# A two-tile feed-forward group with gate and up in one PSUM bank, and the sample tile's second norm moved ahead of tiles 14 and 15

## The chip, the cores and the metric

The kernel runs on all 8 cores of one Trainium2 chip. Each core takes one prompt of 2048 rows and 64 rows of the sample batch; no core waits for another. The metric is device time in microseconds, of the slowest core.

## What is computed

One encoder layer in five steps. The change touches the feed-forward step and the norm ahead of it:

```python
x = x + _rmsnorm(mix, g_mix_post)
h = _rmsnorm(x, g_ffn_pre)
f = (jax.nn.silu(h @ w_ffn_gate) * (h @ w_ffn_up)) @ w_ffn_down
x = x + _rmsnorm(f, g_ffn_post)
return x + jax.nn.sigmoid(x @ w_ple_gate) * (pe @ w_ple)
```

The model width is 1024, the feed-forward width 2816, and p has 256 columns. Ahead of this stand a norm, the input projection, banded attention, multi-scale pooling and the output projection, which the change leaves alone.

## The kernel before

A core's rows are 16 prompt tiles of 128 rows (0 to 15) and one sample tile of 64 rows (16). Every engine's program is written out by hand in one order, with semaphores between them; a `PsumCounts` object hands out the eight PSUM banks of 512 f32 columns and tells each new user what the last one has to have finished. After attention, x1 (the residual stream) lies in DRAM (`sc_x`), and the feed-forward part runs over `GROUPS = ((0, 1, 2), (3, 4, 5), (6, 7, 8), (9, 10, 11), (12, 13), (14, 15, 16))`, which are called groups 0 to 5. Group 4 has two tiles, 256 columns; group 5 has 320.

For each group, TensorE goes over 22 chunks of 128 feed-forward columns (`gate_up`, L617 to L638): eight matmuls for gate (L630) and eight for up (L637), each of 8 contraction blocks, moving operand `hT2`, the group's normed rows transposed. ScalarE makes silu of the gate bank into the one buffer `sg` (L963) and VectorE multiplies it with the up bank into `actT` (L1299). From group 1 on, gate and up have a bank each, (0, 1) for even chunks and (2, 3) for odd ones:

```python
gbank, ubank = (0, 1) if c % 2 == 0 else (2, 3)
```

The gate bank is free again when silu has read it, the up bank when `actT` is written. After the 22 chunks come the down projections of the group's tiles (`down`, L653), two halves of 22 matmuls a tile into two banks, in the order of `down_order` (L307), which also places the next group's norms.

Among the chunks stand steps for the tiles of the group before, "PLE" below: `ple_cast` on ScalarE (L1013, x2b), two DMA transposes on SP's queue (pT at L1675, x2T at L1679), `ple_rows` on TensorE (L718, L728), tanh (L1029), `ple_add` on VectorE (L1345, L1349) and the store of the result, y. In group 4, `ple_rows` of tiles 9, 10 and 11 come after chunks 6, 12 and 18. SP's queue takes for each tile: transposes, y store, then the load of x1 for three tiles on (`xs_load`, L1660), which waits until the y store has left the same buffer.

The second norm of the next group's tiles is made in the same stretch: GpSimd loads x1 into the one buffer `xn[0]` (`x1_load`, L1541), ScalarE squares and sums it (`row_squares`, L868), GpSimd makes the root (L1478, L1481) and the normed rows `hb` (L1534, two buffers, in turn), and then SP transposes them by DMA into `hT2` (L1668) for tiles 3 to 15, and VectorE multiplies by the norm's weights (L1143). Tile 16 goes another way: TensorE transposes `hb` into bank 6 (`norm_transposes`, L436) between the down projections of tiles 12 and 13, and VectorE copies it out (L1160). GpSimd first issues the loads of p rows (`p_load`, L1549) for the tiles two ahead of the three PLE tiles, each of which waits until the pT transpose has read the buffer, and then goes through the norms:

```python
for t in before:
    p_load(t + 2)
for t in after:
    norm_rows("n2", t)
    if t < 16 and t + 1 not in X1_SP:
        x1_load(t + 1)
```

ScalarE squares the first two tiles after chunks 15 and 18, and the third after chunk 21. For group 5 the order is 14, 15, 16.

Of the kernel before, what the change touches and what calls it, by code (L numbers as in the profile page):

```python
# [93 lines left out]
def build_program():  # L94
# [213 lines left out]
    def down_order(g):  # L308

        tiles, after = GROUPS[g], list(GROUPS[g + 1] if g < 5 else ())  # L310
# [14 lines left out]
    PT_AT[1], PR_AT[1] = {5 * t + 5: t for t in range(3)}, {5 * t + 8: t for t in range(3)}  # L325

# [28 lines left out]
    with contextlib.ExitStack() as stack:  # L355
# [62 lines left out]
        def hb_read(n):  # L418

            if n - 17 in N2_DMA:  # L420
                return hT_landed(n - 17)
            key = ("n1", n) if n < 17 else ("n2", n - 17)
            return full[P.bank(key)], P.filled(key)
# [4 lines left out]
        def tensor(pe):  # L428
            def norm_transposes(kind, t, bank):
                n = t if kind == "n1" else 17 + t  # L430
                rows = rows_of(t)
                for s, v in P.take((kind, t), bank, (d_hT[kind], t + 1)):
                    pe.wait_ge(s, v)
# [415 lines left out]
        def scalar(act):  # L849
# [3 lines left out]
            def row_squares(kind, t):  # L853
                rows = rows_of(t)
                n = t if kind == "n1" else 17 + t
                c = stat(kind, t)
# [6 lines left out]
                else:  # L863
                    src = xn[0]
                    act.wait_ge(*((ld_x1, 16 * (X1_SP.index(t) + 1)) if t in X1_SP else (ld_x1g, 16 * (t - 3 - len([u for u in X1_SP if u < t]) + 1))))
# [267 lines left out]
        def vector(dve):  # L1133
# [158 lines left out]
            def times_up(g, c):  # L1292
                n = GN[g]
                uk = ("u", g, c)
                dve.wait_ge(a_sg, act_done(g, c))
# [3 lines left out]
                dve.tensor_tensor(out=actT[:, c, 0:n], in0=PF[P.bank(uk)][:, 0:n], in1=sg[:, 0:n], op=ALU.mult).then_inc(d_act, 1)  # L1299
# [165 lines left out]
        def gpsimd(pool):  # L1465
# [3 lines left out]
            def rstd(kind, t):  # L1469
                rows = rows_of(t)  # L1470
                c = stat(kind, t)
# [4 lines left out]
                else:  # L1476
                    pool.wait_ge(a_sq[kind], t + 1)
                    pool.tensor_scalar(out=stats[0:rows, c + 2:c + 3], in0=stats[0:rows, c:c + 1], scalar1=EPS, scalar2=None,  # L1478
                                       op0=ALU.add).then_inc(g_ep[kind], 1)
                pool.wait_ge(g_ep[kind], t + 1)  # L1480
# [44 lines left out]
            def norm_rows(kind, t):  # L1525
                rows = rows_of(t)
                n = t if kind == "n1" else 17 + t
                c = stat(kind, t)
                src = xn[0]
                rstd(kind, t)  # L1530
                pool.wait_ge(g_rs[kind], t + 1)
# [99 lines left out]
        def sync(sp):  # L1631
# [30 lines left out]
            def norm_transposes(t):  # L1662
                g = [g for g in range(6) if t in GROUPS[g]][0]
                a = 128 * GROUPS[g].index(t)
                sp.wait_ge(*hb_done(17 + t))
                last = ("u", g - 1, NFC - 1)
                sp.wait_ge(full[P.bank(last)], P.filled(last))
                sp.dma_start(out=hT2[:, :, a:a + 128], in_=hb[(17 + t) % 2][:], transpose=True).then_inc(ld_hT[t % 2], 16)  # L1668
# [138 lines left out]
```

## Time and profile before

| what | value |
|---|---|
| median of 3 runs | 810.45 us (809.85 to 811.3) |
| the profiled execution's own time | 814.87 us |
| its span, slowest core (core 3) | 813.1 us |
| spans of the 8 cores | 802.9 to 813.1 us |
| TensorE busy | 771.6 us (95%) |
| VectorE, ScalarE, GpSimd busy | 341.8, 288.0, 212.5 us |
| mean DMA rate of the core | 103 GB/s |
| chain that ended last | TensorE 63%, DMA 5% |

The span runs from a core's first to its last instruction. The profiled execution's time is 1.8 us above the span. Times within the trace are microseconds from the span's start; matmuls are pipelined, so that a row's duration reaches a little into the next row, and the distance between the starts of two rows is the time that one took.

### The profile page before, as it was taken

How to read it: one execution, taken by the hardware profiler on the slowest of the kernel's cores; microseconds unless marked ns; L12 is line 12 of the kernel's file. 1: busy time of each engine (PE TensorE's matmuls, PEld its weight loads, DVE VectorE, ACT ScalarE, POOL GpSimd, SP SyncE). 2: the span in 40 equal slices, each digit the busy share in tenths (PEclk: the TensorE clock that was granted, in tenths of full speed). 3: DMA queues.
4: the chain of work that ended last, by engine and by line, in shares of the span. 5: the costliest groups of instructions: out<-in, count | busy, mean ns of one | idle time of the engine just before them, and what ended most of it. 6: DMA issues, size and time to landing. Idle time of an engine off the chain costs nothing.

```text
span 813.1 us, 12960 instructions; the slowest of 8 cores (802.9 to 813.1 us)
## 1 busy us (share of the span) xinstructions
PE 771.6 (95%) x5020; PEld 462.8 (57%) x5020; DVE 341.8 (42%) x751; ACT 288.0 (35%) x736; POOL 212.5 (26%) x280
## 2 busy tenths in 40 slices
PE   4879999999999999999999999999999999899997
PEld 3657667666555554555545555455555775466643
DVE  3474788677764421522332331333213332332125
ACT  2275778777542231222212222122221231122133
POOL 2274676665721124100320013000111003200010
PEclk9888999999999999999999999999999999999999
DMA  9895539329799997924520234103330245122001
GB/s 194 199 172 110 134 103 196 112 78 177 133 208 193 177 179 138 181 49 105 131 53 17 71 98 104 43 17 98 97 83 1 43 106 127 16 62 55 1 2 64
DMA packets 68221, 83.86 MB, mean 103 GB/s; under 512 B 36344, under 2 KB 50042, under 8 KB 68161
## 3 DMA queue, kind: packets, MB, share of 16 engines
q0 software_dynamic: 21808, 32.02, 25.2%
q1 hardware_dynamic: 45729, 50.28, 21.8%
q10 hardware_dynamic: 624, 0.75, 0.4%
q8 instruction: 40, 0.66, 0.3%
q14 instruction: 20, 0.16, 0.1%
HBM read 83.34 MB, written 17.66 MB: 124 GB/s over the span
## 4 chain that ended last, share of the span: by engine, by line
PE 63%; DMA 5%; DVE 2%; POOL 2%; issue 1%; ACT 1%; SPq 0%; ACTq 0%; POOLq 0%; DVEq 0%
PE PS L630 17%; PE PS L637 17%; PE PS L653 17%; PE PS L728 6%; DMA xn<-sc_x 3%; PE PS L612 3%; PE PS L718 2%; POOL hb L1534 1%; DMA hT<-hb 1%; DMA y_p<-xn 1%; DMA pT<-pbf 0%; DVE PS L1345 0%; ACT hb L868 0%; POOL stats L1481 0%; DMA x2T<-x2b 0%
## 5 line engine op out<-in xcount | busy, mean ns | idle before, releaser
L630 PE MATMUL PS<-hT,wg 128*128 128x384 bf16 (+2 forms) x1056 | 179.3, 313 | 4.0 <-ACT sg L963 2.0
L637 PE MATMUL PS<-hT,wu 128*128 128x384 bf16 (+2 forms) x1056 | 179.2, 313 | 0.8 <-DVE actT L1299 0.8
L630 PEld LDWEIGHTS PS<-hT,wg 128*128 128x128 bf16 x1056 | 102.3, 98 | 61.5 <-issue 2.9
L637 PEld LDWEIGHTS PS<-hT,wu 128*128 128x128 bf16 x1056 | 103.2, 98 | 55.2 <-DVE actT L1299 1.0
L1299 DVE TENSOR_TENSOR actT<-PS,sg 128x384 bf16<-128x384 f32 (+2 forms) x116 | 60.2, 519 | 153.5 <-PE PS L637 142.8
L963 ACT ACTIVATE sg<-PS 128x384 f32<-128x384 f32 (+2 forms) x116 | 53.0, 457 | 149.5 <-PE PS L630 119.0
L1478 POOL TENSOR_SCALAR stats<-stats 128x1 f32<-128x1 f32 (+1 forms) x50 | 12.8, 256 | 239.0 <-ACT hb L868 101.8
L1522 POOL TENSOR_TENSOR Pn<-Sb,stats 128x768 bf16<-128x768 f32 (+3 forms) x36 | 47.3, 1315 | 75.3 <-DVE stats L1258 65.9
L451 PE MATMUL PS<-hT,wA 128*128 128x256 bf16 (+1 forms) x504 | 66.7, 288 | 0.0
L653 PE MATMUL PS<-wd_b,actT 128*128 128x512 bf16 (+1 forms) x272 | 64.6, 381 | 0.0
L653 PE MATMUL PS<-wd_c,actT 128*128 128x512 bf16 (+1 forms) x272 | 63.4, 379 | 0.0
L941 ACT ACTIVATE Sb<-Sb,stats 128x193 f32<-128x193 f32 (+3 forms) x132 | 57.7, 444 | 14.6 <-DVE stats L1244 11.5
L1549 POOL DMA_DIRECT2D pbf<-p_p x16 | 9.0, 565 | 203.9 <-DMA pT<-pbf 203.9
L1308 DVE SCALAR_TENSOR_TENSOR PS<-PS,stats,gb 128x1024 f32<-128x1024 f32 x16 | 20.7, 1291 | 92.8 <-POOL stats L1481 92.8
L728 PE MATMUL PS<-wpg,x2T 128*128 128x512 bf16 x256 | 57.9, 379 | 0.3 <-DMA x2T<-x2b 0.3
L451 PEld LDWEIGHTS PS<-hT,wA 128*128 128x128 bf16 x504 | 50.8, 102 | 9.2 <-issue 0.2
L653 PE MATMUL PS<-wd_a,actT 128*128 128x512 bf16 (+1 forms) x204 | 50.9, 387 | 0.0
L973 ACT ACTIVATE x2b<-PS 128x1024 bf16<-128x1024 f32 x14 | 14.3, 1023 | 94.0 <-PE PS L653 83.3
L1345 DVE SCALAR_TENSOR_TENSOR PS<-sig_x,PS 128x1024 f32<-128x1024 f32 x14 | 17.2, 1230 | 69.1 <-ACT sig_x L1029 69.1
L653 PEld LDWEIGHTS PS<-wd_b,actT 128*128 128x128 bf16 (+1 forms) x272 | 27.0, 99 | 32.4 <-issue 1.1
L653 PEld LDWEIGHTS PS<-wd_c,actT 128*128 128x128 bf16 (+1 forms) x272 | 26.8, 99 | 31.9
L728 PEld LDWEIGHTS PS<-wpg,x2T 128*128 128x128 bf16 x256 | 24.9, 98 | 30.9 <-DMA x2T<-x2b 1.2
(179 smaller groups left out, 983.4 us busy)
## 6 DMA issues: line engine op xcount, KB each, us to landing
xn<-sc_x SPq DMA_DIRECT2D x13, 512.0 KB, 3.7
xn<-sc_x POOLq DMA_DIRECT2D x11, 512.0 KB, 4.5
y_p<-xn SPq DMA_DIRECT2D x11, 512.0 KB, 2.6
xe<-x_p SPq DMA_DIRECT2D x8, 512.0 KB, 6.3
xn<-x_p SPq DMA_DIRECT2D x8, 512.0 KB, 7.4
wg<-w_gate POOLq DMA_DIRECT2D x4, 1024.0 KB, 13.1
wu<-w_up POOLq DMA_DIRECT2D x4, 1024.0 KB, 19.0
sc_x<-xe SPq DMA_DIRECT2D x8, 512.0 KB, 5.7
```

Source lines behind the costliest of these rows:

```text
L451: m = pe.matmul(PF[bank][:, j * n:(j + 1) * n], wA[:, k, wc:wc + 128], hT[s % 2][:, k, 0:n], start=(k == 0), stop=(k == 7))
L612: m = pe.matmul(PF[bank][0:b_ - a, :], src[:, j % 4, a:b_], wo[:, j, hf * 512:(hf + 1) * 512], start=(j == 0), stop=(j == 7))
L630: m = pe.matmul(PF[gbank][:, 0:n], wg[blk][:, k, cc:cc + 128], hT2[:, k, 0:n], start=(k == 0), stop=(k == 7))
L637: m = pe.matmul(PF[ubank][:, 0:n], wu[blk][:, k, cc:cc + 128], hT2[:, k, 0:n], start=(k == 0), stop=(k == 7))
L653: m = pe.matmul(PF[bank + hf][0:rows, :], actT[:, c, j * 128:j * 128 + rows], wd(c)[:, hf * 512:(hf + 1) * 512], start=(c == 0), stop=(c = ...
L728: m = pe.matmul(PF[4 + hf][0:rows, :], x2T[:, k, 0:rows], wpg[:, k, hf * 512:(hf + 1) * 512], start=(k == 0), stop=(k == 7))
L941: act.activation(out=Sb[a % 2][:, pi, 0:1 + nk], in_=Sb[a % 2][:, pi, 0:1 + nk], func=AF.Exp, bias=stats[:, c0 + pi:c0 + pi + 1], scale=1. ...
L963: act.activation(out=sg[:, 0:GN[g]], in_=PF[b][:, 0:GN[g]], func=AF.Silu).then_inc(a_sg, 1)
L1299: dve.tensor_tensor(out=actT[:, c, 0:n], in0=PF[P.bank(uk)][:, 0:n], in1=sg[:, 0:n], op=ALU.mult).then_inc(d_act, 1)
L1308: dve.scalar_tensor_tensor(out=pq[0:rows, :], in0=pq[0:rows, :], scalar=stats[0:rows, c + 4:c + 5], in1=gb[0:rows, :], op0=ALU.mult, op1=A ...
L1345: dve.scalar_tensor_tensor(out=PQ[3][0:rows, :], in0=sig(t)[0:rows, :], scalar=1.0, in1=PQ[3][0:rows, :], op0=ALU.add, op1=ALU.mult).then_ ...
L1522: pool.tensor_tensor(out=Pn[a % 2][:, 0:np_, k0:k0 + nk], in0=Sb[a % 2][:, 0:np_, 1:1 + nk], in1=stats[:, c0 + 8:c0 + 8 + np_].unsqueeze(2 ...
```

## The change

In group 4 chunk c takes one bank, c mod 4: gate goes to its columns 0 to 255 and up to 256 to 511, and the bank's semaphore is raised once, after both. The bank is free again when `actT` of that chunk is written. The second norms go in the order 0 to 13, 16, 14, 15 (`N2_ORDER`), which sets the turn of `hb`, of the statistics' columns and of the loads. Tile 16's transposes by TensorE and its copy by VectorE come after chunk 10 of group 4 and no longer among the down projections; ScalarE squares tiles 16, 14, 15 after chunks 4, 10 and 16; GpSimd issues one p load, then one norm, three times. The tanh of tile 14 in group 5 waits for the transposes of 14 and 15 too, since its output lies over `hb`. The sums done are the same.

```diff
+    N2_ORDER = tuple(range(14)) + (16, 14, 15)
+
+    def place_of(kind, t):
+        return t if kind == "n1" else 17 + N2_ORDER.index(t)
...
             def gate_up(g, c):
                 n = GN[g]
+                if g == 4:
+
+                    bank = c % 4
+                    for s, v in P.take(("g", g, c), bank, (d_act, act_done(g, c))):
+                        pe.wait_ge(s, v)
+                    P.place["u", g, c] = P.place["g", g, c]
+                    if c == 0:
+                        pe.wait_ge(d_hT["n2"], GROUPS[g][-1] + 1)
+                    for w, c0 in ((wg, 0), (wu, 256)):
...
+                            m = pe.matmul(PF[bank][:, c0:c0 + 256], w[blk][:, k, cc:cc + 128], hT2[:, k, 0:256], start=(k == 0), stop=(k == 7))
+                    m.then_inc(full[bank], 1)
+                    return
...
                     gate_up(g, c)
+                    if g == 4 and c == 10:
+                        norm_transposes("n2", 16, 6)
...
                 if t == 14:
                     full_of(("n2", 16))
+                    act.wait_ge(*hT_landed(14)); act.wait_ge(*hT_landed(15))
...
-                after = GROUPS[g + 1] if g < 5 else ()
-
-                next_at = (17,) if g == 0 else (15, 18)
+                after = (GROUPS[g + 1] if g < 4 else (16, 14, 15)) if g < 5 else ()
+
+                next_at = (17,) if g == 0 else (4, 10, 16) if g == 4 else (15, 18)
...
-                dve.tensor_tensor(out=actT[:, c, 0:n], in0=PF[P.bank(uk)][:, 0:n], in1=sg[:, 0:n], op=ALU.mult).then_inc(d_act, 1)
+                dve.tensor_tensor(out=actT[:, c, 0:n], in0=PF[P.bank(uk)][:, u0:u0 + n], in1=sg[:, 0:n], op=ALU.mult).then_inc(d_act, 1)
...
                     times_up(g, c)
+                    if g == 4 and c == 10:
+                        norm_cols("n2", 16)
...
-                for t in before:
-                    p_load(t + 2)
-                for t in after:
+                if g != 4:
+                    for t in before:
+                        p_load(t + 2)
+                for j, t in enumerate(after):
+                    if g == 4:
+                        p_load(before[j] + 2)
                     norm_rows("n2", t)
-                    if t < 16 and t + 1 not in X1_SP:
-                        x1_load(t + 1)
+                    if t != 15:
+                        u = N2_ORDER[N2_ORDER.index(t) + 1]
+                        if u not in X1_SP:
+                            x1_load(u)
```

How the program's order moves stands in three places below. The first is TensorE at the start of group 4's chunks; PS0 is banks 0 and 1, PS1 banks 2 and 3, `wg0` and `wu0` the first block of gate and up weights. Before:

```order
L630 MATMUL PS0<-hT2_138,wg0_49 128x256 [waits d_x2,d_h2]
L630 MATMUL PS0<-hT2_138,wg0_49 128x256 x7
L637 MATMUL PS0<-hT2_138,wu0_53 128x256 [waits d_x2]
L637 MATMUL PS0<-hT2_138,wu0_53 128x256 x7
L630 MATMUL PS1<-hT2_138,wg0_49 128x256 [waits d_x2]
L630 MATMUL PS1<-hT2_138,wg0_49 128x256 x7
L637 MATMUL PS1<-hT2_138,wu0_53 128x256 [waits d_x2]
L637 MATMUL PS1<-hT2_138,wu0_53 128x256 x7
L630 MATMUL PS0<-hT2_138,wg0_49 128x256 [waits a_sg]
L630 MATMUL PS0<-hT2_138,wg0_49 128x256 x7
```

Now:

```order
L637 MATMUL PS0<-hT2_138,wg0_49 128x256 [waits d_h2,d_x2]
L637 MATMUL PS0<-hT2_138,wg0_49 128x256 x7
L637 MATMUL PS0<-hT2_138,wu0_53 128x256 x8
L637 MATMUL PS0<-hT2_138,wg0_49 128x256 [waits d_x2]
L637 MATMUL PS0<-hT2_138,wg0_49 128x256 x7
L637 MATMUL PS0<-hT2_138,wu0_53 128x256 x8
L637 MATMUL PS1<-hT2_138,wg0_49 128x256 [waits d_x2]
L637 MATMUL PS1<-hT2_138,wg0_49 128x256 x7
L637 MATMUL PS1<-hT2_138,wu0_53 128x256 x8
L637 MATMUL PS1<-hT2_138,wg0_49 128x256 [waits d_x2]
L637 MATMUL PS1<-hT2_138,wg0_49 128x256 x7
```

The third chunk waited for silu of the first (`a_sg`) as it took the bank pair again; now four chunks go out before a bank is taken again, and only one wait is left for each chunk.

The second place is TensorE at tile 16's transposes; PS3 is banks 6 and 7, `hb1` the normed rows, `d_y` the last reader of bank 6. Before, between the down projections of tiles 12 (PS0) and 13 (PS2):

```order
L653 MATMUL PS0<-wd_c_135,actT_128 128x512 x8
L436 MATMUL PS3<-ident_65,hb1_71 128x64 [waits g_hb,d_y]
L436 MATMUL PS3<-ident_65,hb1_71 128x64 x7
L653 MATMUL PS2<-wd_a_131,actT_128 128x512 [waits a_sig]
L653 MATMUL PS2<-wd_a_131,actT_128 128x512 x5
```

Now, between chunks 10 and 11 (both in PS1):

```order
L637 MATMUL PS1<-hT2_138,wg2_51 128x256 [waits d_act]
L637 MATMUL PS1<-hT2_138,wg2_51 128x256 x7
L637 MATMUL PS1<-hT2_138,wu2_55 128x256 x8
L444 MATMUL PS3<-ident_65,hb1_71 128x64 [waits g_hb,d_y]
L444 MATMUL PS3<-ident_65,hb1_71 128x64 x7
L637 MATMUL PS1<-hT2_138,wg2_51 128x256 [waits d_act]
```

The transposes left the down projections, where now nothing stands between the two tiles.

The third place is GpSimd's queue in group 4: `pbf` are p rows, `hb` the normed rows, `xn0` the x1 buffer. Before:

```order
L1549 DMA pbf1_134<-p_p 128x256 [waits ld_pT1]
L1549 DMA pbf0_133<-p_p 128x256 [waits ld_pT0]
L1549 DMA pbf1_134<-p_p 128x256 [waits ld_pT1]
L1478 TENSOR_SCALAR stats_66<-stats_66 128x1 [waits a_sq_n2]
L1481 TENSOR_TENSOR stats_66<-stats_66 128x1 [waits g_ep_n2]
L1534 TENSOR_TENSOR hb1_71<-xn0_72,stats_66 128x1024 [waits ld_hT0,g_rs_n2]
L1541 DMA xn0_72<-sc_x1 128x1024 [waits st_x11,g_hb]
L1478 TENSOR_SCALAR stats_66<-stats_66 128x1 [waits a_sq_n2]
L1481 TENSOR_TENSOR stats_66<-stats_66 128x1 [waits g_ep_n2]
L1534 TENSOR_TENSOR hb0_70<-xn0_72,stats_66 128x1024 [waits ld_hT1,g_rs_n2]
L1541 DMA xn0_72<-sc_x1 64x1024 [waits st_x10,g_hb]
L1478 TENSOR_SCALAR stats_66<-stats_66 64x1 [waits a_sq_n2]
```

Now:

```order
L1579 DMA pbf1_134<-p_p 128x256 [waits ld_pT1]
L1508 TENSOR_SCALAR stats_66<-stats_66 64x1 [waits a_sq_n2]
L1511 TENSOR_TENSOR stats_66<-stats_66 64x1 [waits g_ep_n2]
L1564 TENSOR_TENSOR hb1_71<-xn0_72,stats_66 64x1024 [waits ld_hT0,g_rs_n2]
L1571 DMA xn0_72<-sc_x1 128x1024 [waits st_x10,g_hb]
L1579 DMA pbf0_133<-p_p 128x256 [waits ld_pT0]
L1508 TENSOR_SCALAR stats_66<-stats_66 128x1 [waits a_sq_n2]
L1511 TENSOR_TENSOR stats_66<-stats_66 128x1 [waits g_ep_n2]
L1564 TENSOR_TENSOR hb0_70<-xn0_72,stats_66 128x1024 [waits ld_hT1,g_rs_n2]
L1571 DMA xn0_72<-sc_x1 128x1024 [waits st_x11,g_hb]
L1579 DMA pbf1_134<-p_p 128x256 [waits ld_pT1]
L1508 TENSOR_SCALAR stats_66<-stats_66 128x1 [waits a_sq_n2]
```

Tile 16 (64 rows) is normed after the first p load, tile 14 after the second and tile 15 after the third, where all three norms stood behind the third p load.

## Rows read from the trace of the kernel before

**Rows 1.** Spans and mean granted clock of the cores (us)

```profile
core 3: 813.1 us, clock 0.984
...
core 6: 809.3 us, clock 0.990
```

**Rows 2.** Waits of TensorE, core 3, 600 to 813 us: total, times, longest

```profile
PE PS L630 <- ACT sg L963: 2.0, 3, 1.1
```

**Rows 3.** Timeline of TensorE, core 3: start us, us, instruction, idle before it

```profile
626.91 1.04 PE L630 MATMUL PS<-hT,wg 128*128 128x256 bf16 x8
...
630.41 1.04 PE L630 MATMUL PS<-hT,wg 128*128 128x256 bf16 x8
632.20 1.05 PE L637 MATMUL PS<-hT,wu 128*128 128x256 bf16 x8 [0.76 <-DVE actT L1299]
...
648.49 1.05 PE L630 MATMUL PS<-hT,wg 128*128 128x256 bf16 x8 [0.44 <-ACT sg L963]
...
655.49 1.03 PE L718 MATMUL PS<-wpe,pT 128*128 128x512 bf16 x4
...
671.37 1.02 PE L718 MATMUL PS<-wpe,pT 128*128 128x512 bf16 x4 [0.31 <-DMA pT<-pbf]
...
680.53 1.05 PE L630 MATMUL PS<-hT,wg 128*128 128x256 bf16 x8 [1.13 <-ACT sg L963]
...
690.05 1.89 PE L653 MATMUL PS<-wd_c,actT 128*128 128x512 bf16 x8
694.58 0.42 PE L436 MATMUL PS<-ident,hb 64*128 64x64 bf16 x8 [2.63 <-POOL hb L1534]
694.93 2.74 PE L653 MATMUL PS<-wd_a,actT 128*128 128x512 bf16 x6
...
706.04 1.25 PE L630 MATMUL PS<-hT,wg 128*128 128x320 bf16 x8
```

**Rows 4.** Chain of waits, core 3: start us, us, what

```profile
634.12 0.87 PE PS L637 x8
...
663.63 3.34 DMA y_p<-xn
...
667.41 3.83 DMA pT<-pbf
...
675.39 3.64 DMA xn<-sc_x
```

**Rows 5.** Busy time by stretch, core 3: us, PE, PEld, DVE, ACT, POOL, clock, DMA, GB/s

```profile
675.80:682.30 6.50, 5.37 (x50) 4.57 (x49) 3.31 (x4) 3.17 (x6) 2.06 (x4) 1.00 0.46 164
...
694.60:699.60 5.00, 5.00 (x23) 2.06 (x24) 4.15 (x4) 0.00 (x0) 0.70 (x2) 0.66 0.00 2
```

**Rows 6.** Timeline of TensorE, core 0, same columns

```profile
619.72 1.04 PE L630 MATMUL PS<-hT,wg 128*128 128x256 bf16 x8
...
686.49 1.47 PE L653 MATMUL PS<-wd_a,actT 128*128 128x512 bf16 x6
...
696.00 1.25 PE L630 MATMUL PS<-hT,wg 128*128 128x320 bf16 x8
```

**Rows 7.** Timeline of TensorE, core 4, same columns

```profile
626.09 1.04 PE L630 MATMUL PS<-hT,wg 128*128 128x256 bf16 x8
...
700.90 1.25 PE L630 MATMUL PS<-hT,wg 128*128 128x320 bf16 x8
```

**Rows 8.** Timeline of VectorE, core 3

```profile
631.73 0.41 DVE L1299 TENSOR_TENSOR actT<-PS,sg 128x256 bf16<-128x256 f32 x1
...
697.88 1.22 DVE L1143 TENSOR_TENSOR hT<-hT,gcol 128x1024 bf16<-128x1024 bf16 x1
```

**Rows 9.** Timeline of GpSimd, core 3

```profile
655.35 0.53 POOL L1549 DMA_DIRECT2D pbf<-p_p  x1 [25.55 <-DMA pT<-pbf]
671.64 0.53 POOL L1549 DMA_DIRECT2D pbf<-p_p  x1 [15.75 <-DMA pT<-pbf]
```

**Rows 10.** DMA issues, core 3, 590 to 740 us: count, KB each, us to landing

```profile
xn<-sc_x POOLq DMA_DIRECT2D x1, 256.0 KB, 6.9
```

More of the change, by code:

```diff
@@ L308, in down_order @@
     def down_order(g):
-        tiles, after = GROUPS[g], list(GROUPS[g + 1] if g < 5 else ())
+        tiles, after = GROUPS[g], [t for t in (GROUPS[g + 1] if g < 5 else ()) if t != 16]
         out = []
@@ L325, in build_program, with turn @@
     PT_AT[1], PR_AT[1] = {5 * t + 5: t for t in range(3)}, {5 * t + 8: t for t in range(3)}
+    N2_ORDER = tuple(range(14)) + (16, 14, 15)
+    def place_of(kind, t):
+        return t if kind == "n1" else 17 + N2_ORDER.index(t)
+    def turn(kind, t):
+        return N2_ORDER.index(t) if kind == "n2" else t
     def stat(kind, n):
@@ L418, in hb_read @@
         def hb_read(n):
-            if n - 17 in N2_DMA:
-                return hT_landed(n - 17)
-            key = ("n1", n) if n < 17 else ("n2", n - 17)
+            key = ("n1", n) if n < 17 else ("n2", N2_ORDER[n - 17])
+            if n >= 17 and key[1] in N2_DMA:
+                return hT_landed(key[1])
             return full[P.bank(key)], P.filled(key)
@@ L429, in norm_transposes @@
             def norm_transposes(kind, t, bank):
-                n = t if kind == "n1" else 17 + t
+                n = place_of(kind, t)
                 rows = rows_of(t)
-                for s, v in P.take((kind, t), bank, (d_hT[kind], t + 1)):
+                for s, v in P.take((kind, t), bank, (d_hT[kind], turn(kind, t) + 1)):
                     pe.wait_ge(s, v)
@@ L616, in gate_up @@
                 n = GN[g]
+                if g == 4:
[6 more added lines that the diff above has]
+                    for w, c0 in ((wg, 0), (wu, 256)):
+                        blk = min(c // 4, 4)
+                        cc = (c - 4 * blk) * 128
+                        for k in range(8):
+                            m = pe.matmul(PF[bank][:, c0:c0 + 256], w[blk][:, k, cc:cc + 128], hT2[:, k, 0:256], start=(k == 0), stop=(k == 7))
+                    m.then_inc(full[bank], 1)
+                    return
                 if g == 0 and c < EARLY:
@@ L854, in row_squares @@
                 rows = rows_of(t)
-                n = t if kind == "n1" else 17 + t
-                c = stat(kind, t)
+                n = place_of(kind, t)
+                c = stat(kind, turn(kind, t))
                 if kind == "n1":
@@ L864, in row_squares @@
                     src = xn[0]
-                    act.wait_ge(*((ld_x1, 16 * (X1_SP.index(t) + 1)) if t in X1_SP else (ld_x1g, 16 * (t - 3 - len([u for u in X1_SP if u < t]) + 1))))
+                    act.wait_ge(*((ld_x1, 16 * (X1_SP.index(t) + 1)) if t in X1_SP else (ld_x1g, 16 * (turn(kind, t) - 3 - len([u for u in X1_SP if u < t]) + 1))))
                 if n > 1:
@@ L1294, in times_up @@
                 uk = ("u", g, c)
+                u0 = 256 if g == 4 else 0
                 dve.wait_ge(a_sg, act_done(g, c))
@@ L1470, in rstd @@
                 rows = rows_of(t)
-                c = stat(kind, t)
+                n = turn(kind, t) + 1
+                c = stat(kind, turn(kind, t))
                 if kind == "mp" or (kind, t) == ("fp", 16):
@@ L1476, in rstd @@
                 else:
-                    pool.wait_ge(a_sq[kind], t + 1)
+                    pool.wait_ge(a_sq[kind], n)
                     pool.tensor_scalar(out=stats[0:rows, c + 2:c + 3], in0=stats[0:rows, c:c + 1], scalar1=EPS, scalar2=None,
                                        op0=ALU.add).then_inc(g_ep[kind], 1)
-                pool.wait_ge(g_ep[kind], t + 1)
+                pool.wait_ge(g_ep[kind], n)
                 pool.tensor_tensor(out=stats[0:rows, c + 4:c + 5], in0=stats[0:rows, c + 2:c + 3], in1=stats[0:rows, HALF:HALF + 1],
@@ L1526, in norm_rows @@
                 rows = rows_of(t)
-                n = t if kind == "n1" else 17 + t
-                c = stat(kind, t)
+                n = place_of(kind, t)
+                c = stat(kind, turn(kind, t))
                 src = xn[0]
                 rstd(kind, t)
-                pool.wait_ge(g_rs[kind], t + 1)
+                pool.wait_ge(g_rs[kind], turn(kind, t) + 1)
                 if n > 1:
@@ L1664, in norm_transposes @@
                 a = 128 * GROUPS[g].index(t)
-                sp.wait_ge(*hb_done(17 + t))
+                n = place_of("n2", t)
+                sp.wait_ge(*hb_done(n))
                 last = ("u", g - 1, NFC - 1)
                 sp.wait_ge(full[P.bank(last)], P.filled(last))
-                sp.dma_start(out=hT2[:, :, a:a + 128], in_=hb[(17 + t) % 2][:], transpose=True).then_inc(ld_hT[t % 2], 16)
+                sp.dma_start(out=hT2[:, :, a:a + 128], in_=hb[n % 2][:], transpose=True).then_inc(ld_hT[t % 2], 16)
             def ple_transposes(t):
```

4 lines of the change are left out of this document (2 added, 2 removed).

## The prediction

> **What bounds the kernel now.** I read the cores first: they span 802.9 to 813.1 us, the slowest is core 3, and core 6 is next [rows 1]. TensorE is busy for 95% of the span, so the change can only gain where TensorE stands still, or runs slow, in the stretch it touches. The view of the waits has gate matmuls (L630) waiting three times for silu, 2.0 us together [rows 2], and tile 16's transposes (L436) waiting once, for GpSimd's hb. The timeline of TensorE puts them in their places [rows 3]: one stop in front of chunk 2's up (632.20), one in front of chunk 9's gate (648.49), one of the same size in the next third, one in front of `ple_rows` of tile 11 (671.37), one in front of chunk 21 (680.53), and the one at tile 16's transposes (694.58). The group's stage, from its first gate matmul at 626.91 to group 5's at 706.04, takes 79.13 us.
>
> A bracket understates a stop, since a row's end reaches into the next: the real loss is the distance of the starts less what the work takes undisturbed. Half a chunk takes 0.87 us [rows 4], and 630.41 to 632.20 is 1.79, so that stop cost 0.92 where the bracket says 0.76. I add 0.16 to 0.17 to each bracket.
>
> **The bank ring, part by part.** Chunk 2's up waited for `actT` of chunk 0, which VectorE began at 631.73, behind tile 11's output norm [rows 8]. Four banks put the first reuse at chunk 4. Chunks 0 to 3 take 4 x 1.74 = 7.0 us, so chunk 4 comes at 626.91 + 7.0 = 633.9, and `actT` of chunk 0 is done at 632.1: the stop goes, gain 0.92. Silu must now wait for up as well as gate, 0.87 us later; that costs nothing while a bank is wanted back four chunks, 7 us, later, and silu and multiply of a chunk are short: the multiply takes 0.41 us [rows 8], silu about as much. Without this cover each chunk would cost up to 0.87.
>
> The stop at chunk 9 (0.44 in the bracket, 0.61 real) came from silu of chunk 7, queued behind the x2b cast that waits for `ple_add`. With the ring, chunk 7's bank is wanted by chunk 11, 3.5 us after chunk 9. Gain 0.61.
>
> The stop of the same kind in the third after `ple_rows` of tile 10 also goes, but I count **nothing** for it, because another wait is late next. `ple_rows` of tile 11 needs pT of tile 11, and this hangs on the previous `ple_rows` through tanh, `ple_add`, the y store (3.34 us), the x1 load's issue and the transpose (3.83 us), one after another on SP's queue [rows 4]. That chain starts when `ple_rows` of tile 10 ends and takes the same time whatever the chunks do. TensorE already waited for it, 0.31 + 0.17 = 0.48 us [rows 3]; take 0.61 from the chunks between, and the wait becomes 1.09.
>
> Has tile 10's pT the same problem? GpSimd was released by that transpose at 655.35 [rows 9], TensorE used it at 655.49 [rows 3]. At tile 11 TensorE starts at 671.37, 3.96 after the transpose's start at 667.41 and 0.13 after its end at 671.24 [rows 3, 4]; GpSimd goes on at 671.64, 0.4 us after the end [rows 9]. So tile 10's pT was there at about 654.95, usable at 655.1, and had 0.4 us to spare. The change takes 0.61 out of the chunks between and puts 0.35 in (below): 0.26 of the 0.4 are used up. No wait, by a small margin.
>
> The stop at chunk 21 (1.13, real 1.30) was silu of chunk 19, behind the squares of tile 15, which waited for the x1 load that took 3.64 us from 675.39 [rows 3, 4]. This load stood behind the third p load, which waits for tile 11's pT. Two things remove it, the ring and the earlier squares (after chunk 16). Gain 1.30.
>
> **The norms.** Tile 16's transposes cost 0.35 us (694.58 to 694.93) and are moved to chunk 10: 0. Their wait goes: from 690.05 to 694.58 are 4.53 us for eight down matmuls, which at 9.51 us for 44 (core 0, 686.49 to 696.00) [rows 6] take 1.73. Gain 2.80. At chunk 10 hb is long there: x1 of tile 16 is loaded in group 3 and squared after chunk 4, about 637, and a norm by GpSimd and what surrounds it, from p load to the next x1 load, took 3.75 us (671.64 to 675.39) [rows 4, 9], so hb 16 is done near 641; chunk 10 ends at 626.91 + 11 x 1.74 + 4.3 for `ple_rows` of tile 9, about 650.4. Bank 6 is last read by `ple_add` of that tile, which ends 3.6 us after its `ple_rows`, near 647.
>
> After the stop the core ran slow: the granted clock was 0.66 in 694.6 to 699.6, against 1.00 in the stretches with the shorter stops [rows 5]. 1.2 GHz is one level, 2.4 the other, so part of this stretch ran at the lower. The 44 matmuls from 694.93 to 706.04 took 11.11 us against 9.51 on core 0. Gain 1.60, and on core 3 alone: the same rows of the seven other cores show 9.5 to 9.6 us.
>
> Tile 14's norm now stands behind the second p load, at 655.35 - 0.92 = 654.4; 3.75 later, at 658.2, the load of x1 of tile 15 starts, and by 3.64 it has landed at 661.8. The y store of tile 10, which the pT chain hangs on, starts at 663.63 - 0.92 - 0.61 + 0.35 = 662.4 [rows 4]. They miss each other by 0.6 us. The Trainium skill (Trainium Kernel Development and Optimization, Key Constraints) says that DMAs of the SP and POOL queues run on the same 16 engines and interleave; by that rule a full overlap with the load would set the chain back by up to the load's own length, and the sum would be 3.6 instead of 7.2. The nearest row for such a collision is tile 16's load before, 256 KB, which took 6.9 us beside transposes [rows 10] against 3.64 for 512 KB alone: the cost is 0 to 3.3 us, and I take 0.
>
> Norm 15 waits for the third p load, at 671.64 - 1.18 = 670.5, and hb 15 is done near 674, well ahead of the hT transposes that start when the chunks end. In the down part, squares of tile 12's output no longer stand behind those of tile 16, nor its root behind tile 16's norm. VectorE's norm columns of tile 15, which began at 697.88, 3.0 us after tile 13's down matmuls began [rows 8], come no later than that against them, and group 5 wants them 9.5 us after that start. Group 5 then runs as before, earlier as a whole. The new wait of tile 14's tanh is for transposes that landed a group before: 0.
>
> **Sum on core 3:** 0.92 + 0.61 + 0 + 1.30 + 2.80 + 1.60 = 7.2 us. Its stage falls from 79.13 to 71.9 us, its span from 813.1 to 805.9; core 6 at 809.3 [rows 1] gains about 4, so core 3 stays last and this execution would go from 814.87 to about 807.7.
>
> The other cores gain less. The same stage takes 76.28 us on core 0 [rows 6] and 74.81 on core 4 [rows 7], the shortest of all. With the same 71.9 after, they gain 4.4 and 2.9; the first and last row of the stage, read in the same way on all eight cores, put the middle gain near 4.4. The profiled execution is 4.4 us above the median of the runs shown, and core 3's long stop and slow clock (some 3 us more than its neighbours) look like part of that. So for the median I take 4.4 and a little more, since the slowest core is chosen for its stops: 4.7. 810.45 - 4.7 = **805.8 us**, own range 804.4 to 807.0.
>
> **The rivals.**
>
> *Only half of it arrives.* Tile 10's pT has little margin and tile 11's none. If the chain to each grows by 0.9 us, 0.8 is lost at tile 10 and 0.9 at tile 11, and of 4.7 there are 3.0 left: 807.5. For it: thin margins, core to core scatter. Against it: the chain itself gets no new work.
>
> *The slowest core is always one like core 3.* Then the full 7.2 counts: 803.2. For it: such a stop is just what makes a core slowest. Against it: the profiled execution was 4.4 us above the median.
>
> *The gain is given back later.* Were group 5 tied to a transfer that doesn't start earlier, its first gate would wait, and the time stay 810.4. Its only inputs are hT2 and banks 0 to 3, both with margins above, so I see no such tie. The same result comes if the change doesn't do what it says, that is if TensorE goes on stopping because silu waits for both halves: it would have to be 7 us late.
>
> *Slower: the transfers collide.* If the y store of tile 10 and the transpose behind it, 3.34 and 3.83 us [rows 4], each take 6.9 us [rows 10] beside x1 of tile 15, pT of tile 11 comes 3.6 + 3.1 = 6.6 us later. TensorE's stop at `ple_rows` of tile 11 grows from 1.1 to 7.7, against a gain of 4.7 on the median: 812.4. It decides from 4.7 us on. A stop of that size would also bring the slow clock of rows 5, 1.6 more. Against it: by the times above the load has landed first.
>
> *Slower: the clock.* Cycling through more banks could break the run of matmuls so that the clock falls again and again; each fall costs 1.6 [rows 3], and four of them, 6.4, outweigh 4.7: 812.1. The stretch from 675.80, with a stop of 1.3 in it, shows clock 1.00 [rows 5], which speaks against it. This is what the Trainium skill (TensorE: Matmul & The Clock Gate, A second HAM failure mode: psum-queue depth-cycling) describes for a kernel that cycles its PSUM queue.
>
> **How the numbers follow.** A measurement of this kernel can tell about 0.2%, 1.6 us, from no change. Forecast 0.66; half of it 0.14; core 3's full gain 0.08; no change 0.07; collision 0.035; clock 0.015. Faster by over 0.2% is the first three, 0.88; same 0.07; slower 0.05. The range 803.2 to 808.2 takes in the first three with their bounds and leaves out the other 0.12.
>
> **What would show it.** In the new profile: group 4's stage near 72 us on all cores, no stop at chunks 2, 9 or 21; one wait of `ple_rows` of tile 11 for pT of about 0.9 us in the bracket; down projections of tiles 12 and 13 without a gap, 19.0 us, clock 1.00; transposes of tile 16 after chunk 10 without a wait; group 5 as long as before. Wrong would be: a wait at tile 10's `ple_rows`, a load beside the y store of tile 10, or a wait for hT2 at group 5's first matmul.

## The result and the profile after

The changed kernel takes 805.82 us (median of 9 runs), the kernel before 811.32 (median of 9). The ratio of the two is 0.9934, 95% interval 0.9918 to 0.9951: faster by 5.4 us, between 4.0 and 6.7. The forecast was 805.8 from 810.45, a gain of 4.7. The time agrees more closely than the gain, because the kernel before came out 0.9 us slower with more runs. In two runs below, e9 and e10, the second die was disturbed throughout; of those, cores 0 to 3 are read and no ratio is given.

The profiled execution takes 807.5 us. Its cores' spans and mean granted clock:

```profile
core 0: 803.8 us, clock 0.991
core 1: 800.9 us, clock 0.990
core 2: 801.2 us, clock 0.990
core 3: 805.7 us, clock 0.985
core 4: 799.3 us, clock 0.992
core 5: 804.0 us, clock 0.986
core 6: 801.9 us, clock 0.992
core 7: 802.7 us, clock 0.988
```

Core 3 is last again, 7.4 us shorter than before [rows 1]. The timeline of TensorE on core 3 in group 4's stage:

```profile
627.33 1.04 PE L637 MATMUL PS<-hT,wg 128*128 128x256 bf16 x8
...
630.83 1.04 PE L637 MATMUL PS<-hT,wg 128*128 128x256 bf16 x8
631.70 1.04 PE L637 MATMUL PS<-hT,wu 128*128 128x256 bf16 x8
...
647.37 1.04 PE L637 MATMUL PS<-hT,wg 128*128 128x256 bf16 x8
...
650.96 0.40 PE L444 MATMUL PS<-ident,hb 64*128 64x64 bf16 x8
651.29 1.05 PE L637 MATMUL PS<-hT,wg 128*128 128x256 bf16 x8
...
654.80 1.03 PE L741 MATMUL PS<-wpe,pT 128*128 128x512 bf16 x4
...
669.94 1.02 PE L741 MATMUL PS<-wpe,pT 128*128 128x512 bf16 x4 [0.17 <-DMA pT<-pbf]
...
678.73 1.04 PE L637 MATMUL PS<-hT,wu 128*128 128x256 bf16 x8
...
687.38 1.89 PE L676 MATMUL PS<-wd_c,actT 128*128 128x512 bf16 x8
689.10 1.46 PE L676 MATMUL PS<-wd_a,actT 128*128 128x512 bf16 x6
...
698.60 1.25 PE L653 MATMUL PS<-hT,wg 128*128 128x320 bf16 x8
```

Against [rows 3]: chunk 2's up follows its gate after 0.87 us (630.83, 631.70), where 1.79 stood; chunk 9's gate, at 647.37, has no bracket. Tile 16's transposes (L444 now) sit at 650.96 without a wait and take 0.33. One bracket is left, 0.17 us for pT of tile 11 at 669.94. The last half of tile 12's down projection, 687.38, is followed at once by tile 13's at 689.10, and that takes 9.50 us to group 5's first gate at 698.60. The stage is 71.27 us, where it was 79.13. From there to the end of the span are 107.1 us, as before (706.04 to 813.1), so the later groups gave nothing back.

The windows of the down projections show the clock at 1.00 throughout (columns as in [rows 5]):

```profile
679.60:689.10 9.50, 9.50 (x46) 4.30 (x44) 1.65 (x2) 0.38 (x1) 0.00 (x0) 1.00 0.61 148
689.10:694.00 4.90, 4.90 (x24) 2.23 (x23) 2.51 (x3) 1.11 (x2) 0.78 (x2) 1.00 0.01 2
694.00:698.60 4.60, 4.60 (x23) 2.05 (x21) 1.14 (x2) 0.00 (x0) 0.00 (x0) 1.00 0.00 0
```

Read in the same way on all cores, the stage now takes 71.2 to 71.9 us (median 71.3), before 74.8 to 79.1 (median 76.6). The stage alone gives 5.3 us, about what the runs show.

On the other cores that bracket is 0.18 to 0.84 us (cores 0, 1, 2, 5 and 6), and cores 4 and 7 have none; core 7 has one of 0.20 at `ple_rows` of tile 10.

SP's queue on core 3 holds the step that came out otherwise than I had it:

```profile
647.71 0.34 SPq L1720 DMA_DIRECT2D y_p<-xn  x1
650.37 0.33 SPq L1695 DMA_DIRECT2D xn<-sc_x  x1
650.79 1.15 SPq L1711 DMA_TRANSPOSE pT<-pbf  x1
...
662.96 0.34 SPq L1720 DMA_DIRECT2D y_p<-xn  x1
665.62 0.33 SPq L1695 DMA_DIRECT2D xn<-sc_x  x1
666.03 1.15 SPq L1711 DMA_TRANSPOSE pT<-pbf  x1
```

The x1 load (L1695) goes out when the y store before it has landed. So the y store of tile 10 took 2.66 us (662.96 to 665.62), like tile 9's, where it had taken 3.34 [rows 4].

### The profile page after: what moved, and what is told of

Same layout as the page of the kernel before. It is cut to its first block, busy times and chain, and to the rows that moved or that the text cites. A ratio compares the mean times of both kernels' runs of the same rounds, so it can differ in the third digit from the quotient of the medians.

```text
span 805.7 us, 12961 instructions; the slowest of 8 cores (799.3 to 805.7 us)
## 1 busy us (share of the span) xinstructions
PE 770.8 (96%) x5020; PEld 463.1 (57%) x5020; DVE 341.6 (42%) x751; ACT 288.1 (36%) x736; POOL 211.5 (26%) x280
## 4 chain that ended last, share of the span: by engine, by line
PE 70%; DMA 2%; DVE 1%; ACT 1%; issue 0%; SPq 0%; ACTq 0%; DVEq 0%
PE PS L676 20%; PE PS L653 17%; PE PS L660 16%; PE PS L751 7%; PE PS L637 3%; PE PS L620 3%; PE PS L741 2%; DMA y_p<-xn 1%; DMA pT<-pbf 0%; DMA x2T<-x2b 0%; PE PS L725 0%; DVE PS L1372 0%; DVE xn L1376 0%; SPq L1711 0%; ACT sig_x L1055 0%
## 5 line engine op out<-in xcount | busy, mean ns | idle before, releaser
L653 PE MATMUL PS<-hT,wg 128*128 128x384 bf16 (+1 forms) x880 | 156.4, 321 | 0.0
L660 PE MATMUL PS<-hT,wu 128*128 128x384 bf16 (+1 forms) x880 | 156.3, 321 | 0.0
L653 PEld LDWEIGHTS PS<-hT,wg 128*128 128x128 bf16 x880 | 85.4, 98 | 53.6 <-issue 0.4
L660 PEld LDWEIGHTS PS<-hT,wu 128*128 128x128 bf16 x880 | 86.1, 98 | 52.2
```

Source lines behind the costliest of these rows:

```text
L653: m = pe.matmul(PF[gbank][:, 0:n], wg[blk][:, k, cc:cc + 128], hT2[:, k, 0:n], start=(k == 0), stop=(k == 7))
L660: m = pe.matmul(PF[ubank][:, 0:n], wu[blk][:, k, cc:cc + 128], hT2[:, k, 0:n], start=(k == 0), stop=(k == 7))
```

## The experiments

"Stage" is always the distance from group 4's first gate matmul to group 5's. Without any stop it turned out to be 70.8 us (e5 below). Stages and stops are read from one profiled execution of each kernel, ratios from its runs.

**e1: the ring alone.** The kernel before with this in `gate_up`, and the up columns read at 256 by VectorE:

```diff
+                if g == 4:
+                    bank = c % 4
+                    for s, v in P.take(("g", g, c), bank, (d_act, act_done(g, c))):
+                        pe.wait_ge(s, v)
...
```

> Only the ring of four shared banks in group 4; norms, squares and loads in the order of before. Theory (the two parts fix different stops): the stops at chunks 2 and 9, and the one after tile 10's PLE, go, 0.92 + 0.61 + up to 0.61 us. The stop at chunk 21 does not go but moves to the first down matmul: the squares of tile 15 still hold ScalarE, silu of chunk 20 and its multiply come late, and the down projection's bank 0 is the bank of chunk 20; about 1.2 us of stop there. The 1 to 2.6 us stop at tile 16's transposes stays. So 1.5 to 2.1 us faster than before, ratio near 0.998. Rival (the ring alone is the change): all stops but the transposes' go, 3.5 us, and nothing waits at the first down matmul.

Ratio 0.9984 (0.9968 to 0.9999), 1.3 us faster, between 0.1 and 2.6; the stage's median over the cores is 74.8 us, 1.8 less than before, in the forecast 1.5 to 2.1, but the cores spread from 72.6 to 78.8. The stops at chunks 2, 9, 15 and 21 are gone. The brackets from `ple_rows` of tile 11 on, on core 0:

```profile
672.16 1.02 PE L733 MATMUL PS<-wpe,pT 128*128 128x512 bf16 x4 [0.24 <-DMA pT<-pbf]
...
682.76 1.47 PE L668 MATMUL PS<-wd_a,actT 128*128 128x512 bf16 x6 [0.82 <-DVE actT L1315]
...
694.44 0.39 PE L436 MATMUL PS<-ident,hb 64*128 64x64 bf16 x8 [2.01 <-POOL hb L1550]
```

The stop of chunk 21 has moved to the first down matmul (682.76, 0.82 us; 0.66 to 1.65 over the cores), as expected, with the same squares in front of it on ScalarE. The theory holds, the rival fell. Cores 0 to 2 also wait 0.34 to 0.50 us for pT of tile 10.

**e2: the order alone.** The changed kernel without the block above:

```diff
-                if g == 4:
-                    bank = c % 4
...
-                u0 = 256 if g == 4 else 0
+                u0 = 0
```

> Only the new order of the norms, squares and loads; gate and up in a pair of banks each as before. Theory: the stops at chunk 2 (0.9 us) and chunks 9 and 15 (0.6 each) stay; the stop at chunk 21 goes, since the squares of tile 15 come after chunk 16, and the down projections run without a gap and at full clock: 1.3 + 1.6 us or so on a typical core, up to 5.7 on one with a long stop and slow clock. About 3 us faster than before, ratio near 0.996. With e1 the two gains should add up to the 5 us of the whole change. Rival (they don't add, the ring is needed to let the squares be moved): squares after chunks 4, 10 and 16 hold silu and make new stops of 0.5 us or more there.

Ratio 0.9939 (0.9917 to 0.9962), 5.0 us; the stage is 73.0 us on all eight cores, 3.6 less than before's median, with exactly three stops, 0.76 and twice 0.44 or 0.45 in the brackets, at chunks 2, 9 and 15. Nothing stops at chunk 21, in the down part or behind the moved squares. By the stage 1.8 and 3.6 add up to 5.4, against 5.3 for the whole change; by the totals 1.3 and 5.0 make 6.3 against 5.4, with intervals of over 2 us each. The total's gain in e2 is larger than the 3 us of the forecast, and its interval reaches down to 3.1, so I go by the stage.

**e3: two banks.** The whole change with a shallower ring:

```diff
-                    bank = c % 4
+                    bank = c % 2
```

> The whole change, but the ring has two banks (chunk c in bank c mod 2) where it had four. Theory (depth is what removes the stops; reuse waits for actT): a stop of about 1.8 us at chunk 2, of about 1.0 at chunks 9 and 15 each, of 0.6 to 0.9 at chunk 21, together 4.5 us more than the whole change, of which the wait for tile 11's pT gives back a few tenths. The down projections stay without a gap. So 4 us slower than the whole change, about 1 us faster than before, ratio 0.998 to 1.000. Rival (two banks shared are as good as two pairs): stops as in before, 0.9 + 0.6 + 0.6, 2 us slower than the whole change.

Ratio 0.9979 (0.9965 to 0.9993), 1.7 us faster than before. The stage is 75.5 us on all cores, 4.2 more than with four banks. The timeline of TensorE on core 0 has four stops:

```profile
632.11 1.05 PE L637 MATMUL PS<-hT,wg 128*128 128x256 bf16 x8 [1.63 <-DVE actT L1326]
...
649.74 1.05 PE L637 MATMUL PS<-hT,wg 128*128 128x256 bf16 x8 [0.91 <-DVE actT L1326]
...
666.05 1.05 PE L637 MATMUL PS<-hT,wg 128*128 128x256 bf16 x8 [0.91 <-DVE actT L1326]
...
681.56 1.05 PE L637 MATMUL PS<-hT,wg 128*128 128x256 bf16 x8 [0.54 <-DVE actT L1326]
```

They stand at chunks 2, 9, 15 and 21 and all wait for `actT`. With 0.17 added to each they cost 1.8, 1.1, 1.1 and 0.7 us, near the forecast. Two shared banks are worse than two pairs with the same order of the norms (e2, 73.0 us), since gate too then waits for the multiply.

**e4: three banks.**

```diff
-                    bank = c % 4
+                    bank = c % 3
```

> The whole change with three banks in the ring (chunk c in bank c mod 3). Theory (only the first reuse behind a late actT matters): chunk 3 wants the bank of chunk 0 5.24 us after the stage's start, where actT of chunk 0 is done after about 5.3, a stop of 0.1 us or none; chunk 10 wants the bank of chunk 7 at 21.8, where it is free at 21.1. So the same as the whole change within 0.2 us, stage 71.3 to 71.5 us, ratio to before near 0.994. Rival (depth counts as such): a part of the 4.2 us that two banks cost comes back, stage 72 us or more.

The theory failed; the rival's number (72 us or more) came true, but not for its reason. Ratio 0.9951 (0.9926 to 0.9975); the stage is 72.3 to 73.2 us, its median 1.2 more than with four. The brackets of TensorE on core 3:

```profile
668.36 1.02 PE L741 MATMUL PS<-wpe,pT 128*128 128x512 bf16 x4 [0.21 <-DMA pT<-pbf]
...
679.06 1.47 PE L676 MATMUL PS<-wd_a,actT 128*128 128x512 bf16 x6 [0.94 <-DVE actT L1326]
```

No chunk waits for a bank, as with four banks; cores 0, 2 and 6 wait 0.17 to 0.47 us for pT of tile 10. The loss stands at the first down matmul, 679.06, 0.93 to 1.16 us over the cores. With c mod 3 the last chunk, 21, sits in bank 0, which tile 12's down projection takes first; with c mod 4 it is chunk 20, whose multiply is done one chunk earlier. I had checked the reuse within the ring and not the hand-over to the next user.

**e7: that stop longer.** The kernel before, hb of tile 16 made twice:

```diff
+                if (kind, t) == ("n2", 16):
+                    pool.tensor_tensor(out=hb[n % 2][0:rows, :], in0=src[0:rows, :], in1=stats[0:rows, c + 4:c + 5].to_broadcast([rows, 1024]),
+                                       op=ALU.mult).then_inc(g_twice, 1)
+                    pool.wait_ge(g_twice, 1)
```

> The kernel before, with GpSimd making hb of tile 16 twice, one after the other, the same values. Theory (that stop is on the path and counts in full): the stop ahead of tile 16's transposes grows by 1.9 to 2.0 us on every core, to 2.5 to 4.6, and the time by as much. Beyond it, cores whose stop is as long as core 3's 2.6 us then show the slow clock and lose 1.6 us more in the next down projection; if that depends on the length of the stop, most of the 8 cores now show it, and the time is 2 to 3.6 us above before. Rival (the slow clock on core 3 was chance, with no tie to the stop): all cores keep clock 1.00 after stops of 3 us and more, and the time rises by 1.9.

Ratio 1.004 (1.0022 to 1.0058), 3.3 us slower. The stops at the transposes are 2.2 to 4.0 us in the brackets, and the down matmuls after them ran at the lower clock (1.2 GHz) for a while on five of the eight cores. Core 0 first, then core 5, each with its stretch from 684 to 706 (columns as in [rows 5]; the clock is the third number from the end):

```profile
697.60 0.58 PE L436 MATMUL PS<-ident,hb 64*128 64x64 bf16 x8 [4.00 <-POOL hb L1538]
698.11 2.74 PE L653 MATMUL PS<-wd_a,actT 128*128 128x512 bf16 x6
700.65 3.44 PE L653 MATMUL PS<-wd_b,actT 128*128 128x512 bf16 x8
703.92 1.89 PE L653 MATMUL PS<-wd_c,actT 128*128 128x512 bf16 x8
...
684.00:706.00 22.00, 18.00 (x77) 7.69 (x76) 5.90 (x6) 2.27 (x4) 6.76 (x8) 0.84 0.29 63
```

```profile
691.12 0.39 PE L436 MATMUL PS<-ident,hb 64*128 64x64 bf16 x8 [3.15 <-POOL hb L1538]
...
684.00:706.00 22.00, 18.86 (x109) 9.86 (x108) 6.91 (x7) 4.76 (x8) 6.72 (x9) 1.00 0.19 32
```

Core 0 stopped for 4.00 us and its next 14 matmuls took 5.81 us (698.11 to 703.92) instead of 3.0. Taking from each core's down part the 19.0 us of matmuls, 0.33 of transposes and the stop (the distance of the starts less 1.73), cores 0 and 4 lost a further 2.7 to 3.0 us, cores 2, 3 and 6 1.5 to 1.7. Core 5 stopped for 3.15 us and core 1 for 2.91, and neither lost anything. In e1, the three cores with stops of 2.60, 2.76 and 3.04 lost clock, those with 2.01 and less did not. The middle stop in the brackets went from 1.2 us in before to 3.3, as the second hb of 1.9 us adds. So the stop counts in full, and a long one can cost clock as well: of the eleven stops of 2.60 us or more in before, e1 and e7, nine were followed by the lower clock; on the other thirteen cores, which stopped 2.21 us or less there (three of them hardly at all), none was. How much was lost did not follow the length: core 4 lost about 2.8 us in e7 and 2.7 in e1 after stops of 3.20 and 2.76. The rival, a chance without any tie to the stop, falls; but the length of the stop alone does not settle it either (e8 has a fall after a shorter one).

**e8: where the instruction packet falls.** The kernel before with this at the start of TensorE's program:

```diff
             pe.wait_ge(ld_identf, 16)
+            for _ in range(96):
+                pe.wait_ge(ld_identf, 16)
```

> The kernel before with 96 waits that are already met, at the start of TensorE's program, where it waits for the first inputs: all later instructions of TensorE lie further on. In every run so far whose y store of tile 10 took 3.2 to 4.8 us (before, e7), a packet of the instruction queue fell beside it, and in every one where it took 2.65 to 3.0 (the whole change, e1, e2, e3) none did. Theory (the packet, which brings TensorE's instructions, takes one of the DMA engines that the store needs): moved by 96 instructions the packet falls elsewhere, the y store takes 2.65, and the wait for pT of tile 11 (0.25 to 1.8 us) goes or halves. Rival (the packet is no cause, or another engine's): y store still 3.3 us.

The DMA queues on core 3 while the y store of tile 10 is under way, first before, then e8 (packets, MB, share of 16 engines; the store and its us to landing):

```profile
q1 hardware_dynamic: 144, 0.52, 40.1%
q8 instruction: 1, 0.02, 1.7%
...
y_p<-xn SPq DMA_DIRECT2D x1, 512.0 KB, 3.3
```

```profile
q1 hardware_dynamic: 144, 0.52, 48.8%
...
y_p<-xn SPq DMA_DIRECT2D x1, 512.0 KB, 2.7
```

This is one execution, so no ratio is given. With the packet moved the y store takes 2.64 to 2.67 us on cores 0, 3 and 6, and TensorE waits for pT of tile 11 on none of the cores but core 2 (a stop of 0.26 us there), where it had been 0.21 to 1.81 on all but one core in e7 and on all in before. The theory holds: TensorE's own instruction packet delayed the store by about 0.7 us.

Where the packet falls decides. The last of the store's packets, a 4-byte one, came 2.69 us after the issue on core 0 of before and 2.83 on core 3, and there the 16 KB packet began right behind it (2.70, 2.83). On core 6 the 16 KB packet ran from 2.69 to 3.58 us and the store's last one came at 3.57, behind it: so that store took 4.77 us, though 1.2 us from there to the landing stay unexplained. A packet that began 2.38 us behind the issue of tile 11's store on core 0, when its own packets had ended (2.27), left that at 2.62 us. In e1 the packet began 0.5 to 0.8 us ahead of the issue of tile 10's store, and this took 2.6 to 3.0 us.

Core 2 of e8 also shows a fall of the clock after another stop, the one at chunk 21:

```profile
680.85 1.41 PE L630 MATMUL PS<-hT,wg 128*128 128x256 bf16 x8 [1.99 <-ACT sg L965]
```

The granted clock from 681 to 685 is 0.57 there, and the stage takes 77.4 us, where the other cores take 75.0 to 75.6.

**e5: the order of SP's queue.** The whole change, and in the stages of groups 4 and 5 the transposes of the later tiles move here from their place ahead of the y store:

```diff
                     y_store(t)
...
+                    if early and t + 1 in tiles:
+                        x2_transposes(t + 1)
+                        if t + 2 in tiles:
+                            p_transposes(t + 2)
                     xs_load(t + 3)
```

> The whole change, and on SP's queue in the stages of groups 4 and 5 the transposes of the next tiles (x2T of the next, pT of the one after) are issued ahead of the x1 load that waits for the y store. Theory (the waits of TensorE for pT of tiles 11 and 13 come from that queue order): these waits, 0.2 to 0.8 us at tile 11 and 0.2 to 0.6 at tiles 12 and 13 by core, go; group 4's stage is 70.9 to 71.0 us on all cores; 0.3 to 1.0 us faster than the whole change, ratio to before 0.993. Rival (the transposes then collide with the y store, which they were behind): y store and x1 loads land 1 to 3 us later; harmless for TensorE, whose next need of them is a group later, or a new wait of VectorE for xs at tile 12's output norm.

Ratio 0.9905 (0.9878 to 0.9933), 805.38 us. The stage is 70.8 us on all eight cores, equal within 0.01, and TensorE has no stop in it, nor at tiles 12 and 13 in group 5. Against the whole change the stage gives 0.4 to 1.1 us by core, and what follows it another 0.8 on core 3 (106.3 us to the end of the span, 107.1 there). SP's queue on core 7:

```profile
648.04 0.34 SPq L1722 DMA_DIRECT2D y_p<-xn  x1
648.47 1.43 SPq L1717 DMA_TRANSPOSE x2T<-x2b  x1
650.00 1.61 SPq L1711 DMA_TRANSPOSE pT<-pbf  x1
651.70 0.52 SPq L1695 DMA_DIRECT2D xn<-sc_x  x1
```

The transposes of tiles 10 and 11 (L1717, L1711) go out right behind the y store, and the x1 load (L1695), which needs the store landed, no longer stands ahead of them. The y stores of tiles 9 and 10 take 2.9 to 3.1 us beside the transposes, where the whole change has 2.6 to 2.8, so that the rival's collision is there, but small, and none shows as a wait of TensorE.

**e6: the same in every group.** e5 with `early` true for groups 1 to 5.

> As e5, but in the stages of all groups from 1 on. Theory: groups 1 to 3 have 384 columns and five chunks, over 13 us, between two PLE tiles, and no wait for pT shows there; nothing changes against e5, within 0.3 us. Rival (the order also hides something there, or disturbs the hT transposes): the time moves by more than 0.5 us.

Ratio 0.9911 (0.9881 to 0.9941), the stage again 70.8 us. The median is 0.9 us above e5's, more than the 0.3 of the forecast, but the intervals don't tell the two apart.

**e9 and e10: is the new order of the norms needed?** e9 is the kernel before with e5's queue order, e10 is e1 with it; the edits are those shown for e5 and e1.

> The kernel before with SP's queue in e5's order in the stages of groups 4 and 5, nothing else. The stop at chunk 21 and part of the one at tile 16's transposes hang on the third p load, and this on pT of tile 11. Theory (they hang on the squares after chunk 15 too): with pT of tile 11 some 13 us earlier the wait for it and the stop at chunk 21 go, 0.5 + 1.3 us, and the x1 load of tile 16 is issued 2 us earlier, by about as much as TensorE comes earlier, so that the stop at the transposes stays at 1 us or more. The stops at chunks 2, 9 and 15 stay. About 2 us faster than before, ratio 0.9975. Rival (the SP queue was the root of all late stops, and the new order of the norms is not needed): the transposes' stop goes as well, down part 19.3 us, 3.5 us faster.

> As e9, with the ring of four banks as in e1: the whole of e5 without the new order of the norms. Theory: stops at chunks 2, 9, 15, 21 and at the first down matmul all go, and of the stage only the stop at tile 16's transposes stays, 1 to 1.5 us above the 70.8 us of e5: stage 72 to 72.5 us, ratio 0.9925. Rival (the new order of the norms is not needed once the queue is in order): stage 70.8 us, ratio 0.9905 as e5.

On cores 0 to 3 e9's stage is 73.2 to 74.1 us, against 76.3 to 79.1 on the same cores before; the wait for pT and the stop at chunk 21 are gone, the stops at chunks 2, 9 and 15 stay at 0.76, 0.45 and 0.45. The stop at the transposes is 1.05 on core 3, but 0.62 and 0.71 on two and next to none on core 2, where the theory wanted 1 us or more: it lies between theory and rival. In e10 the theory failed and the rival was right: 71.15, 70.82, 70.81 and 70.81 us, with one stop of 0.28.

**e11 and e12: the two side by side.** The kernels of e10 and e5 again, on one chip.

> The kernel of e10 once more, beside e5's on one chip: e10 was disturbed on one die, and on the other its stage took 70.8 us on three cores and 71.2 on the fourth, without the new order of the norms. If the order of SP's queue and the ring are enough, stage 70.8 to 71.2 on all cores here, ratio to before 0.991, within 0.5 us of e5's kernel. If the new order is needed after all, some cores stop at tile 16's transposes for 1 us or more, and the ratio is 0.9925.

> The kernel of e5 once more, beside e10's: stage 70.8 us on all cores, no stop, ratio to before 0.9905 to 0.992.

e11: ratio 0.9912 (0.989 to 0.9933), stage 70.8 us on six cores, 71.3 and 71.4 on two, which stop 0.45 and 0.49 at the transposes. e12: ratio 0.9905 (0.9883 to 0.9927), 70.8 on all eight, 804.97 us; e11's 805.3 can't be told from it. So once the queue is in order and the ring is there, the new order of the norms is worth 0.5 us on some cores and nothing on most. GpSimd, SP's queue and TensorE on core 3 of e11:

```profile
674.76 0.62 POOL L1557 DMA_DIRECT2D xn<-sc_x  x1 [0.30 <-POOL hb L1550]
...
681.35 1.89 POOL L1550 TENSOR_TENSOR hb<-xn,stats 64x1024 bf16<-64x1024 f32 x1
```

```profile
674.69 1.22 SPq L1684 DMA_TRANSPOSE hT<-hb  x1
```

```profile
674.45 1.46 PE L668 MATMUL PS<-wd_a,actT 128*128 128x512 bf16 x6
...
684.04 0.40 PE L436 MATMUL PS<-ident,hb 64*128 64x64 bf16 x8
```

Here the load of x1 of tile 16 is issued at 674.76, just as the chunks end (674.45 is the first down matmul) and 0.07 us behind the first hT transpose (674.69); in before it went out 0.92 us behind it (682.52, 683.44), closer to SP's next load and the transposes after it. It landed in 3.7 us, on the other cores of e11 in 3.8 to 5.0, where before's took 4.3 to 6.9 [rows 10]. hb 16 is done at 681.35 + 1.89 = 683.2, 0.8 us before TensorE comes to it at 684.04. The forecast counted the earlier issue of this load and missed that it also meets less of the crowd.

## Why the prediction was right, and where not

**Chunks 2 and 9.** Right, in mechanism and size: both stops are gone, and e1 and e3 show that they are a matter of when a bank comes free. With the ring at two they come back at the multiply's end, with four nothing waits.

**The third stop and tile 11's pT.** This step missed. I counted nothing, on the premise that the chain from `ple_rows` of tile 10 to pT of tile 11 "takes the same time whatever the chunks do", and had the wait grow to 1.09 us. It shrank to 0.17 + 0.17 = 0.34 on core 3, and only core 2, with a bracket of 0.84, comes near the 0.9 that I had for all. The chain had in it 0.7 us which were not its own: the y store shared its time with a packet of TensorE's instructions (e8), and the change, by moving TensorE's program, moved the packet away; after it none falls beside this store on any core. The term was 0 and measured 0.61 + 0.48 - 0.34 = 0.75. With it, and with 2.7 for the wait at the transposes, the terms come to 7.9, and core 3's stage gained 7.86.

**Tile 10's pT.** The margin of 0.14 us held on seven cores and not on core 7, with a wait of 0.20; in e1 and in e4 three cores each waited there, 0.17 to 0.50.

**Chunk 21.** Right that it goes, with the wrong weight on the ring: e1 shows that the ring only moves this stop to the first down matmul; the earlier squares remove it (e2).

**Tile 16's transposes.** Right: hb 16 was done at 640.6 (forecast near 641), the wait is gone, and the transposes cost the same in their new place. The wait was 2.7 rather than 2.80 us: without a wait, too, the row ahead of them takes 1.82 (e10) and not 1.73.

**The clock.** Right in size for core 3, whose 44 matmuls take 9.50 us. e7 shows that the lower clock follows long stops on other cores too, if not every time, and e8 that it can follow a shorter one.

**The x1 load and the y store of tile 10.** They passed each other as worked out: the load started at 658.73 and landed 3.88 us later, at 662.61, the store started at 662.96. On all cores the load was in 0.3 to 0.8 us before the store. By the rule of the Trainium skill (Trainium Kernel Development and Optimization, Key Constraints) that the queues' DMAs interleave on the same engines, the two would have delayed each other had they met. No run here lets them meet; it was e8's packet and tile 16's load (6.9 us in the thick of the crowd, 3.7 at its front in e11) that showed such sharing.

**From core 3 to the median.** I took 4.7, with a middle gain of 4.4 over the cores. That was misread: with 71.9 after, the eight stages before give a middle gain of 4.7, so that the rule of "a little more" would have led to some 5.0. The middle gain measured was 5.1, the rest by the same third stop; the runs say 5.4. So the exact hit on 805.8 is partly luck: 0.7 us too little gain, against a base that was 0.9 too low.

**The rivals.** No collision, no clock trouble from the ring (the clock is 1.00 through the chunks with two, three and four banks; e1's three falls stand behind its stops at the transposes), nothing given back later.

## What to carry to other kernels

When a bank, buffer or queue slot is what an engine waits for, check the first reuse after a late consumer and also the hand-over to the next stage's first user: three banks and four differ only there. Several late waits can hang on one in-order queue; here, moving transposes ahead of a load that waits for a store did as much beside the ring as rearranging the norms did (70.8 to 71.4 us against 71.2 to 71.9), and both together left the stage without a stop. A DMA duration taken from one execution may hold another queue's packet, so look at which queues were active beside it before carrying it into the new schedule.

## What the runs showed of the hardware

A 16 KB packet of the instruction queue at the end of a 512 KB store delayed its landing from 2.65 to 3.2 or 3.3 us on seven cores of before and to 4.77 on the eighth; one that began when the store's own packets had ended changed nothing. Code that is only moved, by other instructions far ahead of it, changes this. After stops of 2.6 to 4.0 us TensorE's clock fell for the next matmuls on some cores and not on others, at a cost of 1.5 to 3.0 us; the same kernel on one chip showed both (4.00 with the fall, 3.15 without), and e8 a fall after 1.99.
